# Attention with transposed outputs, masks by minima, and three weight casts moved to the q, k, v stage

## What was changed

The values lie in a tile with 64 columns of ones between 64 columns of values; they are now the weights, and the exponentials move past them, 256 columns (two query heads) at a time, into banks 5 and 6. The output comes out transposed, with its sum in the other 64 partitions, and the sink enters by a product of two rows. The mask products go; VectorE takes minima of the exponentials with 0 or 3e38 instead. VectorE takes a reciprocal and a product on 64x256 for each half and writes the transposed output directly, so the transposes and ScalarE's copy go. Each half of the output projection runs behind a head of its own through bank 7, shared with row transposes and logits. One row a block is made from block 5 on, and five instead of four are left behind the last. Three experts are cast in the q, k, v stage, 24 rows a tile, behind a gather; six stay in attention, 48 rows a block.

```diff
...
+MID_CAST = 3
+LATE_CAST = NE - EARLY_CAST - MID_CAST
...
-    C.v_sb = R.t("v", [128, NT0, 4, 65], BF16)
+    C.v_sb = R.t("v", [128, NT0 * 512 + 64], BF16)
+    C.v_heads = C.v_sb[:, 0:NT0 * 512].rearrange("p (t h d) -> p t h d", h=4, d=128)
...
+                if MID_CAST and 1 <= n < 17:
+                    cast_rows(C, e, EARLY_CAST * 128 + (n - 1) * MID_CAST * 8, MID_CAST * 8)
...
-                v_done.up(e.activation(out=C.v_sb[:, 2 * g:2 * g + 2, :, 0:64], in_=C.ps[7][:, :].rearrange("p (t h d) -> p t h d", t=2, d=64), func=AF.Copy), g)
+                v_done.up(e.activation(out=C.v_heads[:, 2 * g:2 * g + 2, :, 64:128], in_=C.ps[7][:, :].rearrange("p (t h d) -> p t h d", t=2, d=64), func=AF.Copy), g)
...
+    XR = 7
+    ROWS_IN_TIME = 11
...
+    def masked_blocks(g):
+
+        return [bi for bi, (kc, vt, mi) in enumerate(key_blocks(heads[g][0])) if mi is not None]
+
     def batch_at(i, hk):
         return range(i - 4, i) if i % 4 == 0 and i >= 4 and hk == 3 else ()
     def row_at(i, hk):
-        if i >= 5 and i % 4 in (1, 2) and hk in (0, 1):
-            return i // 4 * 4 - 4 + (i % 4 - 1) * 2 + hk
-        return None
+        return i - 5 if i >= 5 and hk == 0 else None
...
-                if EARLY_CAST + i < NE:
-                    cast_rows(C, e, EARLY_CAST * 128 + i * 128, 128)
-                e.wait_ge(x_in[i % 6].sem, x_in[i % 6].at(i))
+                cast_rows(C, e, (EARLY_CAST + MID_CAST) * 128 + i * LATE_CAST * 8, LATE_CAST * 8)
...
             def scores(g, i, hk, kb):
-
                 def product(half, bi):
                     bank, col = place(half, bi)
                     p = slice(half * 64, half * 64 + 64)
-                    kc, vt, mi = kb[bi]
-                    m = e.matmul(C.ps[bank][:, col:col + 256].rearrange("p (c n) -> p c n", c=2), C.kT[p, hk, kc:kc + 128],
-                                 C.qT[p, 2 * hk:2 * hk + 2, i * 128:(i + 1) * 128], start=(mi is None), stop=((half, bi) != (0, 4)))
+                    m = e.matmul(C.ps[bank][:, col:col + 256].rearrange("p (c n) -> p c n", c=2), C.kT[p, hk, kb[bi][0]:kb[bi][0] + 128],
+                                 C.qT[p, 2 * hk:2 * hk + 2, i * 128:(i + 1) * 128], start=True, stop=True)
                     s_part.up(m, (g, half, bi))
-
-                def masked(bank, col, cols, bi):
-
-                    m = e.matmul(C.ps[bank][:, col:col + cols], C.ident_b[:],
-                                 mask4[:, kb[bi][2], 0:cols // 128, :].rearrange("p a b -> p (a b)"), start=True, stop=False)
-                    s_mask.up(m, (g, bank))
                 def bank_free(bank):
                     if g >= 1 and bank < nb(g - 1):
@@ -1748,57 +1743,55 @@
                         if bi == 0:
                             bank_free(half)
                         product(half, bi)
-                free, behind = (3, 2) if kb[2][2] is not None else (2, 3)
                 for half in range(2):
                     bank_free(2 + half)
-                    product(half, free)
-                for half in range(2):
-                    if kb[behind][2] is not None:
-                        e.wait_ge(s_part.sem, s_part.at((g, half, free)))
-                        masked(2 + half, place(half, behind)[1], 256, behind)
+                    product(half, 2)
                 if len(kb) == 5:
                     bank_free(4)
-                    masked(4, 0, 512, 4)
-                for half in range(2):
-                    if kb[behind][2] is not None:
-                        e.wait_ge(s_mask.sem, s_mask.at((g, 2 + half)))
-                    product(half, behind)
+                    product(0, 4)
+                product(1, 3)
+                product(0, 3)
                 if len(kb) == 5:
-                    e.wait_ge(s_mask.sem, s_mask.at((g, 4)))
-                    product(0, 4)
                     e.wait_ge(s_part.sem, s_part.at((g, 0, 4)))
                     product(1, 4)
+
+            def values(g, i, hk, kb):
+                tops = masked_blocks(g)
+                for half in range(2):
+                    if g >= 1:
+                        e.wait_ge(o_done.sem, o_done.at(heads[g - 1] + (half,)))
+                    out = C.ps[5 + half][:, 0:256]
+                    h = hk * 4 + half
+                    e.matmul(out, sink_ones[:, 64 - half * 64:192 - half * 64], sink_rows[:, h:h + 3:2, :], start=True, stop=False)
+                    todo = [bi for bi in range(len(kb)) if bi not in tops] + tops
+                    for bi in todo:
+                        bank, col = place(half, bi)
+                        kc, vt, mi = kb[bi]
+                        if mi is None:
+                            e.wait_ge(p_done.sem, p_done.at((g, bank)))
+                        else:
+                            e.wait_ge(masked.sem, masked.at((g, bi)))
+                        c = vt * 512 + hk * 128 + 64 - half * 64
+                        m = e.matmul(out, C.v_sb[:, c:c + 128], PT[g % 2][:, bank, col:col + 256], start=False, stop=(bi == todo[-1]))
+                    pv_mm.up(m, (i, hk, half))
             e.wait_ge(mask_done.sem, mask_done.at(0))
             scores(0, 0, 0, key_blocks(0))
             for g, (i, hk) in enumerate(heads):
-                kb = key_blocks(i)
                 if g + 1 < len(heads):
                     scores(g + 1, *heads[g + 1], key_blocks(heads[g + 1][0]))
-                if g >= 1:
-                    e.wait_ge(o_done.sem, o_done.at(heads[g - 1]))
-                for slot in range(4):
-                    for bi, (kc, vt, mi) in enumerate(kb):
-                        if slot % 2 == 0:
-                            e.wait_ge(p_done.sem, p_done.at((g, place(slot // 2, bi)[0])))
-                        bank, col = place(slot // 2, bi)
-                        col += slot % 2 * 128
-                        m = e.matmul(C.ps[5][:, slot * 65:(slot + 1) * 65], PT[g % 2][:, bank, col:col + 128], C.v_sb[:, vt, hk, :],
-                                     start=(bi == 0), stop=(bi == len(kb) - 1))
-                pv_mm.up(m, (i, hk))
+                values(g, i, hk, key_blocks(i))
                 if rows_made(g - 3) is not None:
                     logits(rows_made(g - 3))
-                if hk == 0 and i >= 1:
-                    o_transposes(i - 1)
-                if hk == 1 and i >= 1:
+                if hk < 2 and i >= 1:
                     if i == 1:
                         e.wait_ge(w_ev.sem, w_ev.at(2))
-                    projection(i - 1)
+                    projection(i - 1, hk)
                 if rows_made(g - 2) is not None:
                     row_transposes(rows_made(g - 2), i - 1)
...
                 if g >= 2:
-                    e.wait_ge(pv_mm.sem, pv_mm.at(heads[g - 2]))
-                kb = key_blocks(i)
-                for bank in range(nb(g)):
-                    half = bank % 2 if bank < 4 else 1
-                    last = 1 if bank < 2 else 4 if bank == 4 else 2 if kb[2][2] is not None else 3
-                    e.wait_ge(s_part.sem, s_part.at((g, half, last)))
+                    e.wait_ge(pv_mm.sem, pv_mm.at(heads[g - 2] + (1,)))
+                last = {0: (0, 1), 1: (1, 1), 2: (0, 3), 3: (1, 3), 4: (1, 4)}
+                for bank in (0, 1, 3, 2, 4)[0:nb(g)]:
+                    e.wait_ge(s_part.sem, s_part.at((g,) + last[bank]))
                     p_done.up(e.activation(out=PT[g % 2][:, bank, :], in_=C.ps[bank][:, :], func=AF.Exp, scale=0.125), (g, bank))
...
-            mask_done.up(e.tensor_copy(out=mask4[:], in_=maskT[:].unsqueeze(2).to_broadcast([128, 2, 4, 128])), 0)
+            self_step(C.dve_step, e, e.tensor_scalar(out=maskT[:], in0=maskT[:], scalar1=0.0, scalar2=3e38, op0=ALU.is_ge, op1=ALU.mult), "f_mask")
+            e.tensor_copy(out=mask4[:], in_=maskT[:].unsqueeze(2).to_broadcast([128, 2, 4, 128]))
...
+            def edges(g):
+                for bi in masked_blocks(g):
+                    mi = key_blocks(heads[g][0])[bi][2]
+                    bank, col = place(0, bi)
+                    if bi < 4:
+                        e.wait_ge(p_done.sem, p_done.at((g, bank)))
+                        part = PT[g % 2][:, bank:bank + 2, col:col + 256].rearrange("p b (c n) -> p b c n", c=2)
+                        top = mask4[:, mi, :, :].rearrange("p (b c) n -> p b c n", b=2)
+                    else:
+                        e.wait_ge(p_done.sem, p_done.at((g, bank)))
+                        part = PT[g % 2][:, bank, :].rearrange("p (c n) -> p c n", c=4)
+                        top = mask4[:, mi, :, :]
+                    masked.up(e.tensor_tensor(out=part, in0=part, in1=top, op=ALU.min), (g, bi))
+
+            def normed(g, i, hk):
+                for half in range(2):
+                    o, z = slice(half * 64, half * 64 + 64), slice(64 - half * 64, 128 - half * 64)
+                    e.wait_ge(pv_mm.sem, pv_mm.at((i, hk, half)))
```

(160 more changed lines are left out.)

15 lines of the change are left out of this document (5 added, 10 removed).

## The computation

```python
D_MODEL, SEQ, CTX_LEN = 1024, 2048, 256
HEAD_DIM, B_Q_HEADS, B_KV_HEADS, B_GROUP = 64, 16, 4, 4
WINDOW = BLOCK = 128

def window_gqa(h, hc, w_qkv, sink, w_o, need_ctx):
    q, k, v = qkv_split(h @ w_qkv)
    qc, kc, vc = qkv_split(hc @ w_qkv)
    q, k = apply_rope(q, ang), apply_rope(k, ang)
    ...
    def block(args):          # 128 queries; their own, the previous and the next block of keys
        valid = ((jnp.abs(kpos[None, :] - qpos[:, None]) <= WINDOW)
                 & (kpos >= 0)[None, :] & (kpos < n)[None, :])
        s_win = jnp.where(valid, q_block @ k_window, -inf)      # scaled by 64 ** -0.5
        s_ctx = q_block @ kc                                    # 256 context keys
        p = softmax(concatenate([sink, s_ctx, s_win])).astype(v.dtype)
        return p[ctx] @ vc + p[window] @ v_window
    return o @ w_o

# around it: x = x + g1 * y;  h2 = modulate(rmsnorm(x, norm2_g), sh2, sc2)
# x = x + g2 * moe(h2, ...)   # router: logits h2 @ router_w, two of 16 experts a token
```

## Where the time went without the edit

| what | value |
|---|---|
| median of 3 runs | 2475.31 us |
| the profiled execution's own time, and its span | 2474.2 us, 2472.6 us |
| core spans, shortest and longest | 2424.9 and 2472.6 us |
| granted TensorE clock, mean of the cores, lowest and highest | 0.808 and 0.82 of full speed |
| busy over the span, TensorE / VectorE / ScalarE / GpSimd | 1653.6 / 861.9 / 828.1 / 656.0 us |
| first and last exponential of attention start | 1568.2 us, 1948.2 us |
| DMA share in 1400 to 1450 us (q, k, v) | 0.46 |
| DMA share in 1850 to 1900 us (attention) | 0.94 |
| an expert's cast in attention, issue to landing (gate and up part, down part) | 96.8 us, 108.6 us |
| its issue on GpSimd (gate and up part, down part) | 635 ns, 554 ns |
| VectorE products of half an output row with the gate in attention, one of 128x512 float32 | 692 ns |

### Its profile

One profiled execution on the slowest core, in us unless ns is written; L12 is line 12 of the kernel. 1 busy time (PEld: TensorE's weight loads), 2 busy tenths in 40 slices (PEclk: granted clock), 3 DMA queues, 4 the chain that ended last, 5 costly groups with the idle time before them and its releaser, 6 DMA issues. The chain is left out here.

```text
span 2472.6 us, 36627 instructions; the slowest of 8 cores (2424.9 to 2472.6 us)
## 1 busy us (share of the span) xinstructions
PE 1653.6 (67%) x11104; PEld 930.8 (38%) x11104; DVE 861.9 (35%) x1534; ACT 828.1 (33%) x1357; POOL 656.0 (27%) x625
## 2 busy tenths in 40 slices
PE   2656889888841878666532665798888618998900
PEld 2333555555421434323212454454444314554400
DVE  1103444443454222211112677323233362332258
ACT  2312444443310222212113433366556302332323
POOL 2020100111102334222126453021110104454267
PEclk9887998999965989888776788697777758999955
DMA  9896666665523899999968441699996107999888
GB/s 180 158 158 120 135 148 144 132 129 122 129 95 64 169 199 201 197 180 190 198 186 219 154 160 63 147 145 127 150 141 141 73 18 222 272 266 291 301 272 297
DMA packets 118017, 413.82 MB, mean 167 GB/s; under 512 B 32848, under 2 KB 34640, under 8 KB 107728
## 3 DMA queue, kind: packets, MB, share of 16 engines
q0 software_dynamic: 73200, 260.32, 56.6%
q1 hardware_dynamic: 44640, 151.16, 17.2%
HBM read 785.66 MB, written 145.29 MB: 377 GB/s over the span
## 5 line engine op out<-in xcount | busy, mean ns | idle before, releaser
L1118 PE MATMUL ps<-pc_wall,pcv_hTv 128*128 x1568 | 397.0, 399 | 75.2 <-DMA pc_wall<-wgu,pc_lidx 62.2
L1118 PEld LDWEIGHTS ps<-pc_wall,pcv_hTv 128*128 128x128 bf16 x1568 | 155.9, 102 | 259.6 <-issue 129.1
L1118 PE MATMUL ps<-pc_wall,pcv_AT 128*128 x784 | 200.5, 402 | 52.4 <-DVE pcv_AT L1233 49.7
L1076 POOL DMA_INDIRECT pc_ring<-h2d,pc_gid x98 | 94.4, 963 | 418.0 <-PE ps L1127 274.6
L1836 ACT ACTIVATE pe_PT<-ps 128x512 bf16<-128x512 f32 x312 | 163.8, 602 | 116.3 <-PE ps L1730 115.6
L1194 ACT ACTIVATE pcv_hTv<-ps 128x1024 bf16<-128x1024 bf16 x98 | 100.4, 1025 | 278.7 <-PE ps L1127 271.6
L1239 DVE COPY pcu_ysb<-ps 128x512 f32<-128x512 f32 x98 | 67.8, 692 | 325.7 <-DMA yd<-pcu_ysb 192.0
L389 POOL DMA_DIRECT2D pb_wa<-ada_w x40 | 22.7, 567 | 509.9 <-PE ps L436 346.6
L485 PE MATMUL ps<-pb_hTg,pb_win 128*128 128x256 bf16 x1152 | 137.5, 283 | 18.9 <-DMA pb_win<-a_w_in 11.8
L519 PE MATMUL ps<-pb_wout,pb_prodT 128*128 128x512 bf16 x576 | 137.8, 401 | 15.8 <-DVE pb_tmp L700 15.8
L488 PE MATMUL ps<-pb_win,pb_hTg 128*128 128x512 bf16 x576 | 131.4, 389 | 11.5 <-DMA pb_win<-a_w_in 11.5
(11 more groups left out here) (254 smaller groups left out, 2704.2 us busy)
## 6 DMA issues: line engine op xcount, KB each, us to landing
yd<-pcu_ysb SPq DMA_DIRECT2D x98, 512.0 KB
pb_wa<-ada_w POOLq DMA_DIRECT2D x40, 512.0 KB, 5.9
wgu_bf<-wgu POOLq DMA_DIRECT2D x9, 2048.0 KB, 96.8
wgu_bf<-wgu POOLq DMA_DIRECT2D x16, 896.0 KB, 10.3
xd<-pb_xr SPq DMA_DIRECT2D x18, 512.0 KB, 4.1
pd_xb<-xd SPq DMA_DIRECT2D x18, 512.0 KB, 4.3
wdn_bf<-wdn POOLq DMA_DIRECT2D x9, 1024.0 KB, 108.6
pb_xin<-x SPq DMA_DIRECT2D x16, 512.0 KB, 5.0
```

What stands on the lines that cost most here:

```text
L1076: E.rows_in[v % RING].landed(e.indirect_dma_start(out=ring[:, v % RING, :], out_offset=None, in_=C.h2d, in_offset=bass.IndirectOffsetOnAxi ...
L1118: return e.add_instruction(mybir.InstMatmult(name=nc.get_next_instruction_name(), engine=mybir.EngineType.PE, ins=[rhs, e.lower_ap(lhsT, f ...
```

## On the chip

Change in run time: +2.8%.

The changed kernel is slower: the ratio of its time to that of the kernel before is 1.028 (95% interval 1.0203 to 1.0357). The median of its four runs is 2572.71 us, against 2480.82 us before; in some runs the cores of one die were granted a lower clock and took longer, and the ratio leaves these out, so that it rests on 2547.1 and 2538.81 us for the changed kernel. The profiled execution took 2547.1 us, with a span of 2545.6 us.

The account below looks back on a forecast made before the run. TensorE was taken to set attention's pace. From 2475 us, 38 saved in attention, 3 added for the fifth row, 10 added for casts and 3 saved on late loads gave 2447 us, range 2415 to 2480.

Parts of the forecast that it names:

- TensorE sets attention's pace: In attention, TensorE was taken as the bound, busy 41.68 of 50 us against 33.62 for ScalarE and 17.16 for VectorE.
- Two reciprocals cost 0.4 to 0.5 us each, like the 425 ns product: On VectorE in attention, each added minimum, reciprocal and product was priced near 0.4 to 0.5 us by the 425 ns product.
- VectorE grows to 3.9 us a head, under TensorE's 4.9: In attention, VectorE's work grows from about 2.0 to 3.9 us a head, still under TensorE's 4.9 or so.
- A third of the gain is lost to VectorE's place between one head's value products and the next: In attention, waits for VectorE, with rows and tails in its queue, take a third of the gain, leaving 38 us saved.
- The forecast's way to the other side: VectorE's in-order chain sets a head at 6.2 us and q, k, v loses 15 us: 2492 us; chance of slower 0.14.
- 57 us less on TensorE: Over all 64 heads of attention, mask products and output transposes go and value products cost more: net 57 us less.
- 3 us for the fifth row behind the last block: Behind attention's last block, one more row left over was to add 3 us.
- 10 us for the casts in q, k, v, by GpSimd's issues: In q, k, v, two issues of 1.2 us, perhaps half hidden, 16 times, with some delay of gathers, add 10 us.
- 3 us back from fewer late loads in attention: In attention, the lighter DMA queue was to save 3 us through fewer late loads of x.

## Review

### Why the prediction was wrong

The kernel was forecast to be 1% faster, at 2447 us, and was 2.8% slower. The main cause is one operation on VectorE, the reciprocal of the sums on 64 partitions by 256 columns. The transposed output has one sum for each query along the free axis, 256 columns in place of 4, repeated on 64 partitions. It took 1755 ns, 128 times: 224.7 us of VectorE in the trace. With that operation alone replaced by a product with a constant of the same size (422 ns), which leaves out the division, the kernel took 2414.6 us, 2.2% less than the kernel before, and attention 292 us, against 416 us with it and 371 us before. Attention in the five kernels, medians of the cores:

| kernel | length, us | VectorE busy, us | TensorE busy, us | TensorE's granted clock |
|---|---|---|---|---|
| before | 370.8 | 111.1 | 312.9 | 0.79 |
| changed | 416.2 | 363.1 | 314.6 | 0.71 |
| changed, window masks left out | 366.8 | 317.7 | 291.8 | 0.76 |
| changed, each reciprocal on half of its columns | 334.9 | 264.6 | 277.7 | 0.82 |
| changed, a product in place of each reciprocal | 291.6 | 203.5 | 255.9 | 0.89 |

1. *TensorE sets attention's pace.* It did before: 41.68 of 50 us busy in a stretch of the stage, VectorE 17.16. It did no longer after: VectorE's share went to 44 of 50 us. The step assumed that the bound would stay where it was.

2. *Two reciprocals cost 0.4 to 0.5 us each, like the 425 ns product.* This step failed, and it is the one that turned the sign. The price was taken from another operation of nearly the same size. The trace of before had reciprocals of its own: 149 to 156 ns on 1 column, 178 ns on 4, and one in the routing of the experts, 266 ns on 18. From 1 to 18 columns that is about 6.5 ns a column, which carried on to 256 gives an estimate of 1.8 us, so the right price could be read before the change was made. On 128 columns the operation took 955 ns and on 256 it took 1755 ns, 6.25 ns a column, where 422 ns for 256 columns is the whole price of a product. In "VectorE: DVE Perf Modes", section "First, the fixed hardware budget", the Trainium skill says that the reciprocal is an iterative divide with a repeat count of 8; read as eight cycles a column at the 0.96 GHz of that page's section "Specifications", that would be 8.33 ns a column, an estimate of 2133 ns for 256. The traces agree that it is several times an ordinary operation, but at 6.25 ns a column the step is 6 cycles of that clock, and the measurement decides.

3. *VectorE grows to 3.9 us a head, under TensorE's 4.9.* It grew to 363.1 / 64 = 5.67 us a head, in heads of 416.2 / 64 = 6.50 us. With the reciprocals replaced it was 203.5 / 64 = 3.18 us, so the forecast was 0.7 us too high apart from the price of the reciprocals. Nothing in the trace of before gives 4.9 us as TensorE's busy time after the change: it is that of before, 312.9 / 64 = 4.89, and with the reciprocals replaced it came to 255.9 / 64 = 4.00. Sized rightly, two reciprocals add 2 x (1755 - 425) = 2.66 us a head to the forecast's 3.9, which gives 6.6 us against the 6.1 that a head took before. That has the right sign, but in part by the 0.7 us too many: VectorE's real 5.67 us is just under the 370.8 / 64 = 5.79 us of an old head by the median core. The right price shows that no gain could be left, and that almost any wait of VectorE would make attention longer than before.

4. *A third of the gain is lost to VectorE's place between one head's value products and the next.* With the reciprocals replaced and every minimum, row and tail in the same order, attention fell by 79 us, more than the 57 us counted before any loss; there the order cost nothing that shows. With the long reciprocals it did cost: VectorE stood idle for 416.2 - 363.1 = 53 us of attention, and its work without these gaps is 363 us, fewer than the 371 us that the stage took before. The forecast's way to the other side, a head of 6.2 us set by this same chain on VectorE, had the mechanism; the head took 6.50 us. When the minima were left out and the reciprocals kept, 45.4 us less of VectorE's time gave 49.4 us less of attention. How the 53 us divide between the order of the queue and the length of the operations in it stays open.

5. *57 us less on TensorE.* With the reciprocals replaced TensorE's busy time over attention fell from 312.9 to 255.9 us, just that, but the agreement is luck. The granted clock of the stage rose from 0.79 to 0.89; busy time times clock is 247 us before and 228 us then, so I estimate that about 19 us of work went and the clock gave the rest. A value product of 256 columns took 89.2 / 512 = 0.174 us of busy time and one of the two sink products 30.4 / 104 = 0.292 us, not the 0.145 us assumed for both. In the changed kernel itself TensorE's busy time did not fall: 314.6 us at a clock of 0.71.

6. *3 us for the fifth row behind the last block.* With the reciprocals replaced that stage took 36.2 us against 32.8 us, 3.4 us more. In the changed kernel it took 43.7 us, and the other 7.5 us are gone when the reciprocals are: the forecast left them out because it had the reciprocals short.

7. *10 us for the casts in q, k, v, by GpSimd's issues.* The size was nearly right: without these casts the stage was 8.9 us shorter. The reason was not: with the same issues for one row each, the stage took 299.2 us, as short as the 300.3 us with no casts in it, so it was the traffic beside the gathers, whose median landing on the slowest core was 7.4 us and went to 5.7 us. The stage grew by 14.6 us in all; 3.1 of the rest lie between its last product and the first exponential, where the masks' and the sink's rows are set up, and were not in the sum. That this set-up takes them was not tested.

8. *3 us back from fewer late loads in attention.* None showed: the stage took 416.2 us with six experts' casts and 416.3 us with nine. With the reciprocals replaced it took 291.6 us with six and 292.4 us with nine, but nine casts no longer fitted into it: the DMA engines were full to its end and beyond, and the experts' stage behind took 390.0 us and not 372.1. So the move of three casts, which costs the q, k, v stage 9 us here and 13 us there, gains the whole kernel 16 us where attention is short (one run, 2431.07 against 2414.64 us).

### What to carry to other kernels

When a change turns a layout round, ask of every small operation what its free size becomes: four sums in four columns became 256 columns here, and one of the shortest operations of the stage became the largest part of its bound. Price it by its own kind in a trace at two sizes, not by another operation of like size; small instances elsewhere in the kernel will do, as 1 and 18 columns would have here. Then add up each engine's work a step against the step's length; an engine at a third of the span was one such term away from setting the pace. Where the sum comes near the old length of the step, the gain is gone, and the waits between the engines come on top.

### What the runs showed of the hardware

- VectorE's reciprocal of float32 took 955 ns on 64x128 and 1755 ns on 64x256, 6.25 ns a column; on 128 partitions it took 178 ns for 4 columns and 266 ns for 18, near the same straight line. A product with a constant on 64x256, read from the same bank, took 422 ns.
- TensorE's granted clock over attention was 0.79 before, 0.71 with VectorE pacing it, 0.76 without the minima, 0.82 with half the reciprocals and 0.89 without them. Its two levels are 1.2 and 2.4 GHz, so a share of 0.71 means that 42% of the stage was at the upper one, and 0.89 means 78%. When VectorE held the stage up, TensorE's products waited and more of the stage passed at the lower clock; what that clock cost by itself was not isolated. In the Trainium skill, "TensorE: Matmul & The Clock Gate", section "What's actually happening", this clock follows how busy the engine has been. The four kernels with the new layout agree: TensorE was busy 76, 80, 83 and 88% of attention at 0.71, 0.76, 0.82 and 0.89. The kernel before, with other products, was busy 84% at 0.79, which is out of that order.
- The casts of three experts moved into a stage whose DMA share was 0.46 still cost it 8.9 us, and nothing was left of that when the same issues carried one row each.
- Casts that had not landed when attention ended held up what came next: with the DMA engines full 25 to 50 us behind the last exponential (share 1.02 against 0.18), the load of a routing table kept VectorE waiting 17.6 us, and the first gather of expert weights came 66.9 us and not 52.5 us behind the last row copy.
